# Gated products, the last merged rows and the third branch's rows kept in PSUM

**Profile.** How to read it: one execution, slowest core, us unless ns; L and a number is a source line. 1 busy time by engine, 2 the same in 40 slices (tenths; PEclk the granted TensorE clock), 3 DMA queues, 4 the chain that set the end, 5 groups by cost and what they waited for, 6 DMA issues and landing times.

```text
span 573.7 us, 8366 instructions
## 1 busy us (share of the span) xinstructions
PE 528.0 (92%) x3413; PEld 389.9 (68%) x3413; DVE 241.8 (42%) x372; ACT 218.9 (38%) x266; POOL 218.9 (38%) x191
## 2 busy tenths in 40 slices
PE   4999999999999999999987957999999999999891
PEld 3999979999998998889986845334443543354230
DVE  3499526623221894254798477111220202021006
ACT  3353692443354756779973052011210201020002
POOL 7376797835436684557799500000000000000000
PEclk9999999999999999999998986999999999999996
DMA  8755643424242442432879659999999999999971
GB/s 238 228 176 140 182 132 112 147 77 144 75 132 89 147 147 79 142 122 100 294 269 403 280 217 367 422 422 421 421 421 421 421 419 423 420 420 423 420 316 73
DMA packets 55580, 147.79 MB, mean 258 GB/s; under 512 B 6269, under 2 KB 37110, under 8 KB 43254
## 3 DMA queue, kind: packets, MB, share of 16 engines
q1 hardware_dynamic: 54166, 145.94, 66.9%
q0 software_dynamic: 288, 1.05, 0.5%
q10 hardware_dynamic: 1088, 0.26, 0.2%
HBM read 146.19 MB, written 1.05 MB: 257 GB/s over the span
## 4 chain that ended last, share of the span: by engine, by line
PE 67%; POOL 5%; DMA 5%; DVE 4%; ACT 2%; issue 2%; SPq 0%; DVEq 0%; POOLq 0%; ACTq 0%
PE ps L1208 25%; PE ps L887 13%; PE ps L898 6%; DMA ring<-in_moe_w_dram 5%; POOL w_lo L566 4%; PE ps L1193 3%; PE ps L856 3%; PE ps L1233 2%; PE ps L1157 2%; PE ps L1017 2%; PE ps L1010 2%; PE ps L1165 1%; POOL out_lo L566 1%; ACT w_hi L599 1%; PE ps L1099 1%
## 5 line engine op out<-in xcount | busy, mean ns | idle before, releaser
L566 POOL TENSOR_TENSOR w_lo<-ring,w_hi 128x512 fp32r<-128x512 f32 x136 | 183.8, 1384 | 101.6 <-ACT w_hi L599 101.3
L887 PE MATMUL ps<-xh,w_hi 128*128 128x256 f32 x480 | 121.4, 292 | 6.1 <-ACT w_hi L599 4.1
L887 PE MATMUL ps<-xl,w_hi 128*128 128x256 f32 x480 | 117.7, 284 | 0.0
L887 PEld LDWEIGHTS ps<-xh,w_hi 128*128 128x128 f32 x480 | 92.6, 193 | 8.3 <-issue 4.9
L887 PEld LDWEIGHTS ps<-xl,w_hi 128*128 128x128 f32 x480 | 92.7, 193 | 0.5 <-issue 0.5
L1208 PE MATMUL ps<-ring,qk 128*64 128x512 f32 x328 | 80.9, 593 | 2.5 <-DMA ring<-in_moe_w_dram 2.5
L599 ACT ACTIVATE w_hi<-ring 128x2048 fp32r<-128x2048 f32 x36 | 68.9, 1915 | 25.6 <-PE ps L898 18.1
L898 PE MATMUL ps<-xh,w_lo 128*128 128x256 f32 x480 | 64.6, 285 | 0.0
L898 PEld LDWEIGHTS ps<-xh,w_lo 128*128 128x128 f32 x480 | 60.1, 191 | 0.5 <-POOL w_lo L566 0.2
L1208 PEld LDWEIGHTS ps<-ring,qk 128*64 128x64 f32 x328 | 26.1, 137 | 47.1 <-issue 46.7
L1679 DVE TENSOR_TENSOR yT<-yT,ps 128x512 f32<-128x512 f32 x8 | 5.5, 688 | 103.1 <-PE ps L1208 103.1
(11 more groups left out here) (324 smaller groups left out, 877.3 us busy)
## 6 DMA issues: line engine op xcount, KB each, us to landing
ring<-in_moe_w_dram SPq DMA_DIRECT2D x61, 1024.0 KB, 19.8
dn<-in_moe_w_dram SPq DMA_DIRECT2D x20, 1024.0 KB, 22.2
ring<-in_w_in_dram SPq DMA_DIRECT2D x18, 1024.0 KB, 5.8
ring<-in_w_merge_dram SPq DMA_DIRECT2D x12, 1024.0 KB, 5.5
tmp<-in_moe_w_dram SPq DMA_DIRECT2D x10, 1024.0 KB, 20.7
xin<-in_moe_w_dram SPq DMA_DIRECT2D x5, 1024.0 KB, 24.8
ring<-in_w_out_dram SPq DMA_DIRECT2D x4, 1024.0 KB, 8.6
ring<-in_w_up_dn_dram SPq DMA_DIRECT2D x2, 1024.0 KB, 5.0
```

The costliest lines, as they stand in the source:

```text
L566: last = nc.gpsimd.tensor_tensor(lo_place(n)[:, part], raw_unit(n)[:, part], hi_place(n)[:, part].bitcast(F32), ALU.subtract)
L887: mm(dst[j], wh[:, k, o:o + P], rhs[:, k, :], start=(k == 0 and rhs is x_hi and j % 2 == 0), stop=False, skip_group_check=True)
```

**Timings so far.**

| | before |
|---|---|
| device time, median of 3 | 576.29 us |
| the profiled execution's own time | 575.45 us |
| its span | 573.7 us |
| TensorE matmuls busy | 528.0 us (92%) |
| VectorE busy | 241.8 us (42%) |
| ScalarE busy | 218.9 us (38%) |
| GpSimd busy | 218.9 us (38%) |
| HBM read | 146.19 MB |

**Task.**

```python
def hybrid_mixer(x, ...):            # x: (1, 256, 1024) fp32
    ...                              # y_a: delta rule, y_b: stick-breaking attention
    y_c = jax.nn.gelu(lru_y) * rg_lru(xc, lru_w_a, lru_b_a, lru_w_x, lru_b_x, lru_lambda)
    gates = jax.nn.sigmoid(x @ w_merge + b_merge).reshape(B, T, 3, D)
    merged = (gates[:, :, 0] * (y_a @ w_up_dn) + gates[:, :, 1] * (y_b @ w_up_sb)
              + gates[:, :, 2] * (y_c @ w_up_lru))
    return merged @ w_out

x = layer_norm(ALPHA * x + hybrid_mixer(x, ...))
x = layer_norm(ALPHA * x + grouped_moe(x, ...))   # 16 experts, 96 MB of weights
```

**Patch.** The product of rows and gate is written over the up product's own two banks instead of `tmp`. The sum for the last two merges (units UP0+4 and UP0+5) is written there too, and ScalarE's rounding and VectorE's difference read it there. The third branch's rows (`yc`) are written to banks 6 and 7 instead of `yT`, and read from there.

```diff
+        yc = flat(ps[:, 6:8, :])
+
+        def up_pair(i):
+            b = up_banks(i)[0]
+            return flat(ps[:, b:b + 2, :])
...
-            step(nc.scalar.activation(flat(y_hi[2]), flat(yT[:, 2]), ACT.Copy), "yc_hi")
+            step(nc.scalar.activation(flat(y_hi[2]), yc, ACT.Copy), "yc_hi")
...
-                step(nc.scalar.activation(flat(xh[:])[:, part], flat(merged)[:, part], ACT.Copy),
+                step(nc.scalar.activation(flat(xh[:])[:, part], up_pair(N_UPS - 2 + half), ACT.Copy),
                      "merged_hi")
...
-                b = up_banks(i)[0]
-                prod = tmp[:, 2, :]
+                prod = up_pair(i)
                 dst = flat(merged)[:, half * 1024:(half + 1) * 1024]
-                last = tt(prod if n else dst, flat(ps[:, b:b + 2, :]), flat(gates)[:, o:o + 1024], ALU.mult)
+
+                last = tt(prod if n else dst, prod, flat(gates)[:, o:o + 1024], ALU.mult)
                 if n:
                     step(last)
-                    last = tt(dst, dst, prod, ALU.add)
+                    last = tt(prod if i >= N_UPS - 2 else dst, dst, prod, ALU.add)
                 step(last, "merged_ready")
...
-            step(tt(flat(yT[:, 2]), flat(lr), flat(raw["ly"]), ALU.mult), "yc_ready")
+            step(tt(yc, flat(lr), flat(raw["ly"]), ALU.mult), "yc_ready")
...
-            step(tt(flat(y_lo[:, 2]), flat(yT[:, 2]), flat(y_hi[2]).bitcast(F32), ALU.subtract), "y_split")
+            step(tt(flat(y_lo[:, 2]), yc, flat(y_hi[2]).bitcast(F32), ALU.subtract), "y_split")
...
-                step(tt(flat(xl[:])[:, part], flat(merged)[:, part], flat(xh[:])[:, part].bitcast(F32),
+                step(tt(flat(xl[:])[:, part], up_pair(N_UPS - 2 + half), flat(xh[:])[:, part].bitcast(F32),
                         ALU.subtract), "merged_split")
```

**Estimate beforehand.** It took GpSimd's split chain, up to out_lo at 311.82 us, as the bound; with VectorE's path last, TensorE would reach 308.3 instead of 311.9 us, 3.5 us less: 576.3 - 3.5 = 572.8 us, range 570.7 to 575.4.

**After the run.** New time over old: 0.9975, so close to no change.

| | before | changed |
|---|---|---|
| device time, median | 576.5 us (22 runs) | 575.1 us (22 runs) |
| ratio of the times | | 0.9975, 95% interval 0.9967 to 0.9983 |
| the profiled execution's span | 573.7 us | 573.8 us |
| VectorE busy | 241.8 us | 234.7 us |
| GpSimd busy | 218.9 us | 211.9 us |

The kernel is faster by 1.4 us, where 3.5 were forecast. The profiled executions differ by nothing (573.7 and 573.8 us): that of the changed kernel happens to come 0.9 us late to the place where GpSimd begins its last long stretch, before any changed step.

What follows compares the result with a forecast made beforehand.

Steps and rivals of the forecast that it cites:

- GpSimd's low parts end last, and not TensorE: Before w_out: the chain of waits runs through GpSimd's splits, entering TensorE only when out_lo is finished at 311.82 us.
- GpSimd loses 6.9 us to VectorE's steps with two SBUF operands, and that 5.5 of them go: Twelve GpSimd parts, 289.7 to 311.8 us: shared SBUF access costs 6.9 us; the change removes about 5.5.
- seven VectorE steps get 1.0 us shorter each: Four adds, two xl differences and the y_lo difference: one operand in PSUM, 1.2 us instead of 2.2.
- the path by VectorE ends last, with `xl` there at 306.5 us: From w_out's second low part, near 301.8 us: product 1.2, sum 1.2, ScalarE's rounding 1.1, xl 1.2.
- the high products then take 1.8 us: w_out's first high products on TensorE, after xl: 1.8 us, bringing TensorE to 308.3 us instead of 311.9.
- the experts' weights move with the mixer's end: Expert weight loads wait for the mixer's end, so its 3.5 us gain carries to the kernel's time.

**Why the prediction was wrong.**

The prediction gave 572.8 us (570.7 to 575.4) against a measured 575.1: inside the range, but with a gain of 1.4 us where 3.5 were forecast.

**The main cause of the small gain is TensorE's clock.** The change makes TensorE finish the mixer's last up product earlier without making its next operand, `xl`, ready as early; it now pauses 3.8 us in one piece, and the granted clock is at 0.50 (1.2 GHz) exactly when w_out's first product runs. Its first eight high products took 3.78 us, the next four low ones 1.71 and the next eight high ones 2.12. With 3.3 us of empty products put into that pause, and nothing else altered, the clock stayed at 1.00, the same three groups took 2.11, 0.91 and 1.81 us, and the kernel took 573.2 us: ratio to the kernel before 0.9932 (0.9919 to 0.9946), a gain of 3.9 us. The changed kernel without them stood at 0.9975 (0.9967 to 0.9983) over 22 runs and at 0.9965 (0.9950 to 0.9980) over twelve on a second occasion, a gain of 1.4 to 2.0 us. Measured from the place where GpSimd's last long stretch begins to the start of the experts' first gather, the kernel before took 66.05 us, the changed one 65.89 and 64.32 in two profiles, and the one with the filled pause 62.96. The Trainium skill, in TensorE: Matmul & The Clock Gate (What's actually happening), has two levels, 1.2 and 2.4 GHz, with idleness leading to the lower; the traces agree, 0.50 and 1.00 in every slice in which the clock didn't change.

**That GpSimd's low parts end last, and not TensorE: right.** Before, w_out's first low products waited for GpSimd's `out_lo` until 311.8 us.

**That GpSimd loses 6.9 us to VectorE's steps with two SBUF operands, and that 5.5 of them go: right in mechanism and nearly in size.** The twelve parts up to the end of `out_lo` that the sum was about went from 22.1 to 17.2 us, 4.9 less. What stayed is one part of 3.23 us instead of 1.27, beside VectorE's own difference for w_out's second unit, which still reads two SBUF operands. With a useless add of the old kind put in, 1.22 us long, GpSimd was 1.2 us later again. The Trainium skill, in SBUF — State Buffer (Who interferes with whom), says the same: a VectorE instruction with two SBUF inputs contends with a GpSimd instruction that reads SBUF, one with at most one such input, outside VectorE's 2-port modes, does not. Both halves agree here: beside VectorE steps that read PSUM a part took 1.26 to 1.30 us.

**That seven VectorE steps get 1.0 us shorter each: right,** from 2.2 to 2.3 us down to 1.22.

**That then the path by VectorE ends last, with `xl` there at 306.5 us: nearly.** It was there at 308.0, or 307.1 when the 0.9 us by which that profile ran late is taken off, and at 306.9 in a second profile taken the same way. Of the missing 0.6 us about 0.3 is ScalarE's, which rounds w_out's last unit first (until 305.8 us, having waited 2.4 us for its load) and only then the merged rows, which VectorE had summed by 305.4. So the chain that ended last runs through that load, and not through VectorE's sums. Another 0.3 is that VectorE's low part of w_out's second unit, counted from the place where GpSimd's last stretch begins, was done that much later than the sum had it. With the last rows put back in SBUF, their difference again 2.3 us long, the kernel took 576.2 us, ratio 0.9990 (0.9976 to 1.0003): the difference for `xl` does lie on the path.

**That the high products then take 1.8 us: this is the step that failed.** They took 3.78 us in one profile and 3.49 in another, at the low clock for all or most of it, and 2.11 with the clock held up. I took their length from a stretch at full clock, and summed waits without asking what a wait does to TensorE; the sum has no line on when TensorE would be done with the last up product, 304.3 us in the changed kernel, 3.8 us ahead of `xl`. And the trace before had the warning in it, low products of 3.61 us right behind a pause of 2.1, where further back they took 2.18. There the low clock cost nothing that could be seen in the trace: with that kernel's pauses filled, w_out's low products still waited for GpSimd as long as before (29.1 us from the same place against 29.0), and the time ratio was 0.9987 (0.9974 to 0.9999). The change moved the low clock from a shadow onto the path. Over the first three groups it cost 2.8 us in one profile and 1.4 in the other, by the lengths with the pause filled.

**That the experts' weights move with the mixer's end: right, within the noise.** The 3.1 us won at the first gather with the pause filled came out as 3.9 (3.1 to 4.7) at the end, although their stream runs at 405 to 426 GB/s from 340 to 540 us.

So the forecast of 3.5 us is near what the change is worth with the clock held up: 3.9 us (3.1 to 4.7) against the kernel before as it stood. Against the kernel before with its own pauses filled (0.9987) the two ratios give 3.2 us.

**What to carry to other kernels.**

When a change makes an engine ahead of TensorE faster, write down where TensorE will then stand idle, and price the products behind the pause at either clock: here a low clock behind a pause off the path cost next to nothing, and one behind a pause on the path 1.4 to 2.8 us. If a pause can't be closed, a few products of constants into an unused bank fill it, but size them by a row of the trace: here 14 brought the ratio to the kernel before down from 0.9965 to 0.9932, and 28, which outlast the pause by 2.4 us, to no better than 0.9984. Moving one operand of VectorE's two-operand steps to PSUM paid twice beside a busy GpSimd here, once on each engine.

**What the runs showed of the hardware.**

- VectorE and GpSimd take turns when VectorE reads two SBUF operands, and who starts first decides who waits. In the kernel before, a GpSimd part of 1.27 us was under way when a VectorE sum of 1,024 columns began, and the sum took 2.28 us. In the changed kernel with a useless add, the add began 0.02 us ahead of GpSimd's part; it took 1.22 us and the part 2.36. So about 1.1 us of the old steps' 2.2 to 2.3 was waiting. Not every long step is such a wait: a difference that reads its rows with a stride took 2.02 us at 345 us, where GpSimd was long idle.
- In the changed kernel a pause of 3.8 us in one piece came with 1.2 GHz, and in the kernel before one of 2.1 us did, with three shorter ones between 288 and 297 us. With the useless add the waits were 1.6 and 1.9 us with 2.2 us of products between, and the clock stayed at 2.4 GHz, but that is one execution. It took 572.65 us, and the changed kernel without the add took as little in single runs (572.63 and 572.00), so that two short pauses are better than a long one is not shown.
- For the same code and nearly the same pause (3.8 and 3.6 us) the low clock lasted to 314 us in one profile and to about 311 us in another: its cost varies from execution to execution by over 1 us of time.
